# 120 semaphore increments around TensorE's warm-up products in a hybrid decoder layer

## What was changed

TensorE executes `e.sem_inc(lead_run, 1)` 40 times ahead of its wait for `ones`, and 10 times behind each of the 8 warm-up products. The semaphore `lead_run` is new, and nothing waits for it.

```diff
+LEAD_FIRST, LEAD_A_WARM_UP = 40, 10
...
-        consts_set = sem("consts_set")
+        consts_set, lead_run = sem("consts_set"), sem("lead_run")
...
+            def lead(n):
+                for _ in range(n):
+                    e.sem_inc(lead_run, 1)
+
+            lead(LEAD_FIRST)
             e.wait_ge(consts_set, 1)
 
             def fill(n):
 
                 for _ in range(n):
                     e.matmul(psum[:, STAT_BANK, 0:P], ones[:, :], ones[:, :], start=True, stop=True)
 
-            fill(WARM_UPS)
+            for _ in range(WARM_UPS):
+                fill(1)
+                lead(LEAD_A_WARM_UP)
```

## The program it belongs to

```python
hn = rms_norm(h, norm1)
u_conv, u_pool, q, k, v, gates = jnp.split(hn @ w_in, splits, axis=-1)
y_a = conv_module(u_conv, ...)
y_b = pool_mixer(u_pool, w_pool_grp, pool_scale)
y_c = stick_breaking_attention(q, k, v) @ w_attn_out
g = jax.nn.sigmoid(gates).reshape(b, l, 3, D_MODEL)
mixed = g[:, :, 0] * y_a + g[:, :, 1] * y_b + g[:, :, 2] * y_c
h = h + mixed @ w_o
h = h + gated_conv_mlp(rms_norm(h, norm2), w_up, ffn_dw_w, ffn_dw_b, w_down)
return rms_norm(h, final_norm)[:, N_META:]
```

## Where the time went without the edit

| | before |
|---|---|
| time of the profiled execution | 348.3 us |
| span of the slowest core in it | 346.5 us |
| spans of the 8 cores | 344.7 to 346.5 us |
| granted TensorE clock, mean of a core | 0.996 to 1.000 |
| PE busy | 337.9 us (98%) |
| DVE, ACT, POOL busy | 176.2, 152.9, 88.8 us |
| share of the 16 DMA engines, 12 to 21 us | 0.98 to 1.06 |
| HBM read | 73.22 MB |

### One profiled run, no edit

The page is one execution under the profiler, slowest core; times in us unless marked ns, Lnnn a source line. Parts: engine busy times, 40 slices in busy tenths (PEclk is TensorE's granted clock), DMA queues, the critical chain, the costliest instruction groups (busy, mean ns, idle before and its releaser), DMA issues.

```text
span 346.5 us, 6244 instructions; the slowest of 8 cores (344.7 to 346.5 us)
## 1 busy us (share of the span) xinstructions
PE 337.9 (98%) x2512; PEld 320.1 (92%) x2512; DVE 176.2 (51%) x389; ACT 152.9 (44%) x279; POOL 88.8 (26%) x79
## 2 busy tenths in 40 slices
PE   8989999999999999999999999999999999999993
PEld 7989999999999987888888999999999999999992
DVE  1374889999733423444555441166443444434442
ACT  1163665103224824566655003486545455454524
POOL 3020551404332201200000111164444324443220
PEclk9999999999999999999999999999999999999998
DMA  5999999884443205954401999998999999990001
GB/s 148 322 331 328 317 331 323 235 251 129 123 121 123 61 2 135 311 166 168 133 0 35 255 321 307 342 363 279 291 326 314 303 315 335 309 333 13 1 2 61
DMA packets 20765, 74.16 MB, mean 214 GB/s; under 512 B 2304, under 2 KB 2560, under 8 KB 20352
## 3 DMA queue, kind: packets, MB, share of 16 engines
q1 hardware_dynamic: 20592, 73.50, 67.2%
q10 hardware_dynamic: 144, 0.26, 0.2%
HBM read 73.22 MB, written 0.52 MB: 213 GB/s over the span
## 4 chain that ended last, share of the span: by engine, by line
PE 90%; DMA 4%; SPq 2%; ACT 1%; issue 1%; DVE 0%; ACTq 0%
PE psum L1579 25%; PE psum L1326 14%; PE psum L1294 9%; PE psum L1293 9%; PE psum L1295 9%; DMA early_raw<-weights 4%; PE psum L1541 4%; PE psum L1598 3%; PE psum L1604 3%; PE psum L1600 3%; PE psum L1374 2%; PE psum L1511 2%; PE psum L1468 2%; PE psum L1451 1%; PE psum L1498 1%; SPq L685 1%
## 5 line engine op out<-in xcount | busy, mean ns | idle before, releaser
L1579 PEld LDWEIGHTS psum<-hn_normed,raw 128*128 128x128 f32 x672 | 78.3, 190 | 1.7
L1579 PE MATMUL psum<-hn_normed,raw 128*128 128x130 f32 x672 | 78.4, 274 | 0.0
L642 POOL TENSOR_TENSOR slab_lo<-raw,slab_hi 128x768 fp32r<-128x768 f32 x24 | 43.6, 1818 | 66.3 <-ACT slab_hi L931 66.3
L1326 PE MATMUL psum<-xg,raw 128*128 128x130 f32 (+2 forms) x368 | 47.5, 287 | 0.7 <-DMA raw<-weights 0.7
L1326 PEld LDWEIGHTS psum<-xg,raw 128*128 128x128 f32 x368 | 46.0, 196 | 1.3 <-DMA raw<-weights 1.2
L1255 DVE SCALAR_TENSOR_TENSOR acc<-psum,cols,acc 128x128 f32<-128x128 f32 x48 | 16.8, 351 | 46.9 <-ACT acc L962 46.9
L962 ACT ACTIVATE acc<-psum,cols 128x128 f32<-128x128 f32 x48 | 19.3, 453 | 29.7 <-PE psum L1579 29.5
L1293 PE MATMUL psum<-x_hi,wk_hi 128*128 128x256 f32 (+1 forms) x80 | 25.1, 314 | 0.0
L931 ACT ACTIVATE slab_hi<-raw 128x1024 fp32r<-128x1024 f32 x24 | 24.9, 1042 | 0.0
L1295 PE MATMUL psum<-x_hi,wk_lo 128*128 128x256 f32 (+1 forms) x80 | 24.3, 304 | 0.0
L1294 PE MATMUL psum<-x_lo,wk_hi 128*128 128x256 f32 (+1 forms) x80 | 24.3, 304 | 0.0
(11 more groups left out here) (202 smaller groups left out, 664.4 us busy)
## 6 DMA issues: line engine op xcount, KB each, us to landing
raw<-weights SPq DMA_DIRECT2D x114, 512.0 KB, 7.7
early_raw<-weights SPq DMA_DIRECT2D x13, 512.0 KB, 15.2
x_past<-x_past SPq DMA_DIRECT2D x2, 1024.0 KB, 17.1
raw<-weights SPq DMA_DIRECT2D x6, 256.0 KB, 8.3
x_past<-x_past SPq DMA_DIRECT2D x1, 1088.0 KB, 20.1
final_g<-final_norm SPq DMA_DIRECT2D x1, 512.0 KB, 7.1
x_past<-x_past SPq DMA_DIRECT2D x1, 384.0 KB, 11.4
own_block<-x_own SPq DMA_DIRECT2D x1, 324.0 KB, 3.6
```

What stands on the lines that cost most here:

```text
L642: e.tensor_tensor(slab_lo[j % SPLITS][:, part], raw_of(("down", j))[:, :, :].rearrange("p k n -> p (k n)")[:, part], slab_hi[j % SPLITS][: ...
L1326: last = e.matmul(psum[:, unit_bank(u), 0:TC - t0], w[:, k, :], xg[:, k, t0:TC], start=k == 0, stop=k == KC - 1)
L1579: last = e.matmul(psum[:, UP_BANKS[j % 3] + which, 0:T], w[:, k, :], normed[:, k, :], start=k == 0, stop=k == KC - 1)
```

## Measured

Run time went up by 3.8%.

With the 120 increments the kernel takes 361.0 us (median of 6 executions, 360.94 to 361.11) against 347.4 us for the kernel before (347.33 to 347.81): ratio 1.0385, 95% interval 1.0373 to 1.0398 (the two medians alone give 1.039). It is nearly 4% slower, and the forecast was no change.

The account below looks back on a forecast made before the run. The prediction took TensorE to bound the kernel, at 90% of the chain of waits. It summed 348.3 + 1.8 (late start and slow rate) - 1.2 (absorbed by waits for weights) = 348.9 us, range 347.2 to 351.2 us.

Parts of the forecast that it names:

- the price of one increment: On TensorE's stream at the start: 0.04 to 0.08 us for an increment, an estimate from two GpSimd fills 0.04 us apart.
- Hiding behind the products: In the warm-up: ten increments, 0.4 to 0.8 us, run beside or just outlast a product of 0.47 us.
- The prediction's strongest way to a slower kernel: At the warm-up: increments of 0.12 us wait for the product before; it ends near 19 us; 360 us; over 2% slower 0.04.
- The slow rate: At the first real products: 1 us for a 2 us delay at half cost, with thinner warm-up together about 1.8 us.
- a thinner warm-up: At the first real products: the rate may double some 3 us later, another 1.5 us at most, half of it counted.
- What absorbed it: Behind the start: TensorE's waits for weights, 1.3 and 0.7 us, absorb some 1.2 us of the delay.

## Review

### Why the prediction was wrong

**What the loss is.** The main cause is that the 120 increments run one after the other in TensorE's instruction stream at 0.153 us each, 18.4 us in all, ahead of the first real product, that is, the first product on weights and not on `ones`. That product starts at 19.36 us instead of 5.13 to 6.14 us (4.76 on one core), 13.9 us later on the mean of the eight cores, and TensorE, busy for 98% of the span before, is the engine that bounds the kernel. With 75 warm-up products in a row instead of 8, and no increments, the first real product started at 19.7 to 20.8 us and the kernel took 359.4 us against 347.2 us for the kernel before on the same chip (ratio 1.0350, 95% interval 1.0324 to 1.0376), nearly the 361.0 us of the changed kernel; with the same count of 120 added by the eight warm-up products as they end, no loss was seen (369.94 us against 370.68 us for the kernel before on the same chip).

**The step that failed: the price of one increment.** The prediction took 0.04 to 0.08 us for an increment, from two fills of GpSimd that start 0.04 us apart. Measured are 0.154 us for the 40 in front and 0.153 us for those between the products. GpSimd's fills are another engine's instructions, and they overlap; their distance said nothing of TensorE's stream. The 40 in front therefore cost 5.9 us and not 1.3 to 2.9 us, and the warm-up ended at about 18.4 us, where 6.2 to 10.4 us had been given. With the price two to four times too low, the start came out about 2 us late in the prediction's sum and 13.9 us late on the chip.

**Hiding behind the products: the form was right.** It was assumed that increments run beside the warm-up product ahead of them. They do: ten increments and one product take 1.53 us together, not 1.53 + 0.47. But at 0.153 us each, ten outlast a product (0.47 us in the row of eight before) three times over, so the product hides and the increments show. The prediction's strongest way to a slower kernel had a price of 0.12 us, increments that wait for the product ahead of them, and 360 us. Its price was too low, its wait was not there, and by luck the two misses cancelled: its time was near the measured 361.0 us. A slowdown of over 2% had been given a chance of 0.04.

**The slow rate: a second, smaller miss.** TensorE starts at half its rate and doubles it early in the kernel. The prediction gave the delay at half price (1 us of 2), if the rate doubles at its old moment, and 0.75 us for a thinner warm-up. The rate did not double at its old moment. In the kernel before, the first 16 real records (the first two rows here are those of core 5, the next two those of core 7) took 2.7 us to 4.6 us on seven cores, and 1.42 + 1.35 us on the eighth, so the rate doubled somewhere between 5 and 11 us of the span, at another moment on each core:

```profile
6.14 4.62 PE L1326 MATMUL psum<-xg,raw 128*128 128x160 f32 x16 [1.26 <-DMA raw<-weights]
10.57 0.64 PE L1311 MATMUL psum<-ones 128*128 128x128 f32 x4
...
4.76 1.42 PE L1326 MATMUL psum<-xg,raw 128*128 128x160 f32 x8
6.74 1.35 PE L1326 MATMUL psum<-xg,raw 128*128 128x160 f32 x8 [0.56 <-DMA raw<-weights]
```

In the changed kernel they took 4.2 to 4.6 us on all eight, 0.26 to 0.29 us a record, behind the warm-up with gaps, which had gained nothing when the real work began. The Trainium skill's page "TensorE: Matmul & The Clock Gate" (Part 1, "What's actually happening") says that the slow state is the default and that activity releases it; the rows agree, and so do the windows of the run with the 120 increments amid the feed-forward stage, where the granted clock stood at 0.50 behind a gap of 15.2 us and was back at 1.00 in the window that began 4 us later. Against the kernel before the changed kernel loses little by it. A fixed point to measure by is the start of the row of 40 records (12.18 us on core 0 before, 26.75 us in the changed kernel). From the first real product to there the changed kernel needs 6.7 us on the mean of the cores, the kernel before 6.1 us, of which some 0.35 us are waits for weights, and the one with 75 warm-up products, fast from the start, 4.4 us. So the slow rate costs 2.3 us in the changed kernel, but the kernel before already paid some 1.4 us of that, and the difference is 0.5 us of the 13.4, net of the waits.

**What absorbed it.** The prediction let 1.2 us go into TensorE's waits for weights. The row of 40 records starts at 26.0 us instead of 11.65 us (means of eight cores, +14.4 us), the median span of a die grew from 345.2 to 358.5 and 358.7 us (+13.4): 1.0 us came back behind it. This term held. Both waits for weights, 1.3 and 0.7 us on the slowest core, are gone from the changed kernel's list (of the 0.7, 0.57 us lay ahead of the first real product and is in the 13.9 already). The slack is worth about 1 us whatever the delay, so it hides much of a small one and little of a large one: a start 2.3 us late, by 60 instructions of met waits in the same places, cost about 1.2 us (348.5 us, ratio 1.0034), one 13.9 us late cost 13.4.

**The sum again, with the measured price:** 13.9 us of late start, plus 0.5 us at the slow rate, less 1.0 us absorbed, is 13.4 us. The three terms are read from the traces between fixed points, so they must add up to the growth of the spans, 13.4 us; the times grew by 13.6 us (361.0 - 347.4). What tests the account are the runs above: a start as late without increments lost nearly as much.

**How the profile hides it.** An increment has no row and no busy time. It shows only in three places: the count of instructions (6364 against 6244, +120), the idle time put down to "issue", and the distance between the products on either side. That increments queue up one behind the other while the product runs on is what the traces show (1.53 us for ten and a product). The Trainium skill's page "Perfetto Trace Analysis" (section "Sequencer-only Instruction (DRAIN, etc)") says the same of the order: the sequencer takes the next instruction only after it has pushed the semaphore update of the one before. The rows agree in that the increments take their turns one after another; where in the 0.153 us the push lies they do not show.

### What to carry to other kernels

An instruction that does nothing but count still takes its turn in the stream: ahead of work that bounds the kernel, with nothing issued before it to work off, it is paid in full (0.153 us here), less what the waits that stood there anyway take back. If a count is needed, let an instruction that runs anyway add it. To price a kind of instruction, use a row of the same engine; if there is none, let the range reach several times the nearest one, above all when the price is multiplied by 120.

### What was not expected of the hardware

- An increment on TensorE's stream took 0.153 us, and an instruction of two met waits 0.11 us, both without any busy time in the profile.
- The warm-up with gaps did not bring TensorE to its fast rate on any of eight cores (first real records 0.26 to 0.29 us each), while the one without gaps had done so on one core by its end (0.18 us a record from 4.76 us on) and on another not before 10 us (4.62 / 16 = 0.29 us a record).
- In the first microseconds of the kernel the records' granted clock says 1.00 while the products run at half rate; only behind the gap of 15.2 us in the middle of the kernel did it show the 0.50. At the start the durations of the records have to be read instead. Two windows of core 0 in the kernel before (us, PE busy and records, granted clock, DMA share, GB/s) have the same clock and nearly twice the records in one:

```profile
6.00:7.00 1.00, 1.00 (x6) 1.00 0.68 197
12.00:13.00 1.00, 1.00 (x11) 1.00 1.08 386
```
